# Constant tables kept resident, and the sample's output projection and expert queries computed from tile 5's weight pieces

### Which function is being tuned?

```python
q, c_kv, k_pe, rq, rk, rv, rg = mixer_inputs(x, pos, ...)       # one norm, one joint projection
mla = softmax(q @ k.T * scale + causal) @ v                     # latent attention, 8 heads
inner = einsum('bihd,bjhd->bhij', q, k) * dmat                  # retention, dmat[i,j] = g**(i-j) for i >= j
o = inner @ v + (q @ R) * cross                                 # cross[i] = g**(i+1)
R = g**c * R + (k * k_dec).T @ v
h = x + concat(mla, silu(rg) * group_norm(o)) @ w_o             # output projection
xn = rms_norm(h, ffn_w)
q = xn @ w_peer_q                                               # 8 heads x 2 halves of 128
s1, s2 = q1 @ keys1.T, q2 @ keys2.T                             # 128 keys each
experts, g = top16 of the 256 sums of (top16 s1) + (top16 s2)   # per head, softmax gates
y = h + sum(g * gelu(xn . peer_u[experts]) * peer_v[experts])   # 128 experts of 16384 per token
```

### Which lines change?

`table` goes. The causal mask of the diagonal block (128 x 128) is resident and added to the scores by a TensorE product with the identity; the ffn weights are resident; the retention decay is split into a resident 0/1 triangle and row factors on keys and output, so that R's part of the output accumulates in the same PSUM region. The sample's output projection runs in tile 5 (`SHARE`) with each of that tile's output pieces, its queries with each of that tile's query pieces. `h`, `xn` and the queries (32 tokens) go to DRAM and come back behind tile 7. There only the search, the gates and the experts of the sample are left; the twelve piece loads are gone, and `LAST` spreads the same 142 slots differently. Two small buffers of the expert path are also folded into others.

```diff
-    return order + [(TILES, w) for w in range(O_0, PIECES)]
+    return order
...
-        LAST = [9, 9, 5, 3, 3, 3] + [3, 3] * H + [2, 2] + [58]
+        LAST = [5, 5] * H + [62]
...
 # SyncE, each tile
-                sp.dma_start(table[:], decay_in).then_inc(tile_in, 16)
-                load_mask(t)
-                    sp.wait_ge(sT_ready, B_TILES.index(t) + 1)
-                    sp.dma_start(table[:], ffn_w.partition_broadcast(P)).then_inc(ffn_in, 16)
-                if t not in B_TILES:
-                    sp.wait_ge(scores_ready, H * (t + 1))
-                    sp.dma_start(table[:], ffn_w.partition_broadcast(P)).then_inc(ffn_in, 16)
+                if t == SHARE:
+                    store_rest(h_rows, h_S, S_MADE["h"])
+                    store_rest(xn_rows, xn_S, S_MADE["xn"])
...
+                if t == SHARE:
+                    sp.wait_ge(rest_pq, H)
+                    sp.dma_start(pq_rows, pq_S.rearrange("p h j t -> p (h j t)")).then_inc(rest_queries_out, 16)
 # SyncE, behind tile 7
-            for w in range(O_0, PIECES):
-                load_piece(TILES, w)
-                if w == O_0 + 3:
-                    store_y(TILES - 2)
+            store_y(TILES - 2)
+            sp.wait_ge(acc_set, TILES)
+            sp.dma_start(h_cur[0:ST], h_rows).then_inc(rest_back, 16)
 # TensorE, tile 5: a second product with each piece
+                for c in range(DC):
+                    mm = pe.matmul(ps[:, 4 + s % 2, 256 + j * ST:256 + (j + 1) * ST], weights_of(SHARE, PQ_0 + s)[:, c, j * P:(j + 1) * P],
+                                   xnT_S[:, c], start=(c == 0), stop=(c == DC - 1))
 # TensorE, attention: the mask
+                    mm = pe.matmul(ps[:, 2 + t // 4, (t % 4) * P:(t % 4 + 1) * P], ident[:], causal[:], start=False, stop=True)
 # TensorE, behind tile 7
-                out(t, n, slots)
-                for s in range(H + 1):
-                    peer(t, s, n, slots)
+                pe.wait_ge(rest_back, 16 * 2)
+                for h in range(H):
+                    pe.wait_ge(keys_copied, H * t + h - 1)
+                    for a, kk in enumerate((k1T, k2T)):
+                        mm = pe.matmul(ps[0:n, 6 + h % 2, a * P:(a + 1) * P], pq_back[:, h, a, :], kk[:], start=True, stop=True)
+                    mm.then_inc(keys_ps, 1)
+                    slots()
+                    slots()
 # VectorE
-                do(dve.tensor_tensor, half(inT, 0), heads(bank(0), P), half(dec_in, 0), ALU.mult)
+                do(dve.tensor_tensor, half(inT, 0), heads(bank(0), P), over(upto[:], 1, [P, 4, P]), ALU.mult)
```

More of the change, by code:

```diff
@@ L38 @@
 GUESTS = tuple(t + 1 for t in HOSTS)
+SHARE = 5
+S_MADE = {name: i + 1 for i, name in enumerate(("x", "xT", "q", "q_copied", "q_latent", "mla", "h", "xn"))}
+S_IN_PSUM = {name: i + 1 for i, name in enumerate(("x", "q", "q_latent", "mix", "xn"))}
 EPS = 1e-6
@@ L127, in turn_order @@
     order = []
-    for t in range(TILES + 1):
-        order += [(t, j) for j in range(0 if t < TILES and t not in GUESTS else 1, 3)]
+    for t in range(TILES):
+        order += [(t, j) for j in range(1 if t in GUESTS else 0, 3)]
     return order
 def wide_order():
-    return [step for step in turn_order() if step != (TILES, 1)]
+    return turn_order()
 def square_order():
@@ L151, in square_order @@
         order.append((t, 4))
-    return order + [(TILES, 4)]
+        if t == SHARE:
+            order.append((TILES, 4))
+    return order
 TURN_NO, WIDE_NO, SQUARE_NO = numbered(turn_order()), numbered(wide_order()), numbered(square_order())
@@ L211, in hybrid_decoder_step @@
         k2T = sb("k2T", [P, P])
-        dec_cross = sb("dec_cross", [P, H])
+        dec_out = sb("dec_out", [P, H])
+        causal = sb("causal", [P, P])
+        upto = sb("upto", [P, P])
+        none = causal[:, 0:1]
         dec_k = sb("dec_k", [P, H])
@@ L400, in hybrid_decoder_step @@
         kpw8 = arena[:, 3744:4000]
-        root_s = (table[:, 0:288], table[:, 288:576], table[:, 576:864])
-        mla_s = qflat[0:ST, 0:512]
+        root_s = (lat[:, 0:288], latn[:, 0:288], th[:, 0:288])
+        h_S = kT[0:ST, :, 768:896]
+        mix_S = kT[0:ST, :, 896:1024]
+        xn_S = mix_S
+        mla_s, ret_S = mix_S[:, 0:4], mix_S[:, 4:8]
+        mixT_S = spare_v[:, 1024:1280].rearrange("p (c t) -> p c t", c=DC)
+        xnT_S = spare_v[:, 1280:1536].rearrange("p (c t) -> p c t", c=DC)
+        pq_S = spare_v[:, 1536:2048].rearrange("p (h j t) -> p h j t", h=H, j=2)
+        xn_back = resid[0:ST]
+        pq_back = xT[:, 0:4].rearrange("p c q -> p (c q)").rearrange("p (h j t) -> p h j t", h=H, j=2)
         Zs = kT[:, 0]
@@ L494, in hybrid_decoder_step @@
         pair_in = sem("pair_in")
-        s_mla_taken = sem("s_mla_taken")
         s_mix_out = sem("s_mix_out")
-        s_mix_in = sem("s_mix_in")
+        rest_in = sem("rest_in")
+        rest_T = sem("rest_T")
+        rest_pq = sem("rest_pq")
+        rest_out = sem("rest_out")
+        rest_queries_out = sem("rest_queries_out")
+        rest_back = sem("rest_back")
         s_pages_in = sem("s_pages_in")
@@ L537, in hybrid_decoder_step @@
         s_oT = sem("s_oT")
-        N_CONST = 14
+        N_CONST = 17
         PROJECT = [3, 3, 4, 4, 3, 3]
@@ L680, in front, with store_rest @@
                         load_pages(B_TILES.index(t + 1), w - PQ_0 - 2)
+                if t == TILES - 1:
+                    load_tile(TILES)
                 if t + 1 in HOSTS:
                     load_guest(t + 2)
+                if t == SHARE:
+                    sp.wait_ge(rest_pq, H)
+                    sp.dma_start(pq_rows, pq_S.rearrange("p h j t -> p (h j t)")).then_inc(rest_queries_out, 16)
+            def store_rest(rows, src, made):
+                sp.wait_ge(s_made, made)
+                sp.dma_start(rows.rearrange("t (c q) -> t c q", c=DC), src).then_inc(rest_out, 16)
             def load_guest(g):
@@ L788, in _ @@
             sp.wait_ge(R_stored, 16)
-            sp.wait_ge(s_mix_out, 16 * 2)
+            sp.wait_ge(s_mix_out, 16)
+            sp.wait_ge(rest_out, 16 * 2)
+            sp.wait_ge(rest_queries_out, 16)
             sp.wait_ge(pair_out, 32 * len(HOSTS))
@@ L847, in set_acc @@
                 n, place = (ST, place_s) if t == TILES else (P, place_p)
-                pe.wait_ge(h_moved, t + 1)
+                if t == TILES:
+                    pe.wait_ge(rest_back, 16 * 3)
+                else:
+                    pe.wait_ge(h_moved, t + 1)
                 if t:
@@ L873, in turn @@
             def turn(t, j, src, n):
[L875 to L878, removed]
+                pe.wait_ge(wide_ready, wide_no(t, j))
                 for c in range(DC):
@@ L905, in sample_piece, with turn_rest, rest_out_piece, rest_peer_piece @@
                 mm.then_inc(piece_done, 1)
+            def turn_rest(src):
+                for c in range(DC):
+                    mm = pe.transpose(ps[:, 6, c * ST:(c + 1) * ST], src[:, c, :], ident[0:ST, 0:ST])
+                mm.then_inc(s_in_psum, 1)
+            def rest_out_piece(w):
+                if w == O_0:
+                    pe.wait_ge(rest_T, 1)
+                i = w - O_0
+                for c in range(DC):
+                    mm = pe.matmul(ps[0:ST, 6 + i // 2, (i % 2) * PIECE:(i % 2 + 1) * PIECE], mixT_S[:, c], weights_of(SHARE, w)[:, c, :],
+                                   start=(c == 0), stop=(c == DC - 1))
+                mm.then_inc(piece_done, 1)
+            def rest_peer_piece(s, j):
+                if s == 0 and j == 0:
+                    pe.wait_ge(rest_T, 2)
+                for c in range(DC):
+                    mm = pe.matmul(ps[:, 4 + s % 2, 256 + j * ST:256 + (j + 1) * ST], weights_of(SHARE, PQ_0 + s)[:, c, j * P:(j + 1) * P],
+                                   xnT_S[:, c], start=(c == 0), stop=(c == DC - 1))
+                if j == 1:
+                    mm.then_inc(piece_done, 1)
             def turn_guest(t):
@@ L936, in piece @@
                     guest_piece(t, w)
+                elif t == SHARE and O_0 <= w < PQ_0:
+                    rest_out_piece(w)
                 else:
@@ L1021, in retention_turn @@
             def retention_turn(t, n, banks):
-                for src, b in zip((rq, rk), banks):
+                for src, b in zip((rq, of_s(t, rk, kd)), banks):
                     for r in range(4):
@@ L1060, in qkv_and_retention @@
                 pe.wait_ge(v_ready, t + 1)
-                pe.wait_ge(R_ready, t + 1)
-                pe.wait_ge(kd_ready, t + 1)
                 for h in range(H):
                     a = 64 * (h % 2)
[L1065 to L1069, removed]
+                    mm = pe.matmul(ps[a:a + 64, 4, (h // 2) * 64:(h // 2 + 1) * 64], kd[:, h * 64:(h + 1) * 64],
                                    rv[:, h * 64:(h + 1) * 64], start=True, stop=True)
-                mm.then_inc(cross_ps, 1)
+                mm.then_inc(state_ps, 1)
                 slots()
+                pe.wait_ge(R_ready, 2 * t + 1)
```

(81 more changed lines are left out.)

149 lines of the change are left out of this document (74 added, 75 removed).

### Where does the old version spend its time?

The page is one execution under the profiler, slowest core; times in us unless marked ns, Lnnn a source line. Parts: engine busy times, 40 slices in busy tenths (PEclk is TensorE's granted clock), DMA queues, the critical chain, the costliest instruction groups (busy, mean ns, idle before and its releaser), DMA issues.

```text
span 3719.7 us, 37700 instructions
## 1 busy us (share of the span) xinstructions
PE 2468.1 (66%) x11828; PEld 1309.4 (35%) x11828; DVE 2459.1 (66%) x8388; ACT 433.8 (12%) x980; POOL 2134.3 (57%) x2118
## 2 busy tenths in 40 slices
PE   6677555878655777595655666595665677577646
PEld 5643133644331334362232233372332234223200
DVE  4686657767677775856567755856667766857642
ACT  1102000112101221111000110111100110000000
POOL 0146644555646655546655666546665666578765
PEclk8787667898877778797777777797877788766667
DMA  6489889998999989999999999999999999999998
GB/s 239 176 308 352 325 317 369 368 353 310 358 381 369 351 325 366 375 341 380 374 401 354 389 353 394 384 330 379 372 411 373 384 366 395 366 411 374 346 364 332
DMA packets 373386, 1321.87 MB, mean 355 GB/s; under 512 B 60962, under 2 KB 72418, under 8 KB 352962
## 3 DMA queue, kind: packets, MB, share of 16 engines
q0 software_dynamic: 304128, 1107.43, 78.2%
q1 hardware_dynamic: 69058, 212.03, 14.9%
HBM read 1311.41 MB, written 7.88 MB: 355 GB/s over the span
## 4 chain that ended last, share of the span: by engine, by line
PE 24%; issue 23%; DVE 22%; another core or an unknown queue 10%; DMA 9%; POOL 6%; SPq 4%; ACT 1%; DVEq 0%; ACTq 0%; POOLq 0%
DVE u_ring L1785 8%; PE ps L932 6%; PE ps L869 6%; DMA wbuf<-weights 4%; DMA v_ring<-down_rows,codesT 3%; POOL v_ring L824 3%; POOL u_ring L811 3%; DVE arena L1751 3%; PE ps L1132 2%; PE ps L922 2%; DMA u_ring<-up_rows,codes 2%; PE ps L1185 2%; SPq L712 1%; DVE idx L1751 1%
## 5 line engine op out<-in xcount | busy, mean ns | idle before, releaser
L824 POOL DMA_INDIRECT v_ring<-down_rows,codesT x1056 | 1065.9, 1009 | 790.7 <-PE ps L869 366.0
L811 POOL DMA_INDIRECT u_ring<-up_rows,codes x1056 | 1067.2, 1011 | 782.7 <-issue 297.1
L1785 DVE CUSTOM_DVE_ANT_0 u_ring<-u_ring,xn 128x512 f32<-128x512 f32 x2112 | 1334.1, 686 | 245.4 <-DMA u_ring<-up_rows,codes 194.5
L869 PE MATMUL ps<-v_ring,Z 128*32 128x512 f32 x4096 | 994.7, 760 | 555.5 <-ACT Z L1366 210.9
L869 PEld LDWEIGHTS ps<-v_ring,Z 128*32 128x32 f32 x4096 | 148.7, 123 | 1074.3 <-issue 424.9
L1132 PE MATMUL ps<-xT,wbuf 128*128 128x128 f32 (+1 forms) x2176 | 344.1, 317 | 93.0 <-DMA wbuf<-weights 51.8
L1132 PEld LDWEIGHTS ps<-xT,wbuf 128*128 128x128 f32 x2176 | 313.4, 227 | 236.7 <-issue 160.6
L932 PE MATMUL ps<-wbuf,xT 128*128 128x256 f32 (+2 forms) x1184 | 302.0, 413 | 96.3 <-DMA wbuf<-weights 46.1
L932 PEld LDWEIGHTS ps<-wbuf,xT 128*128 128x128 f32 (+1 forms) x1184 | 235.6, 206 | 182.2 <-DMA wbuf<-weights 62.3
L1785 DVE DVE_READ_ACCUMULATOR2_ANT dots<- 128x1 f32 x2112 | 170.0, 80 | 1.4 <-issue 1.4
L1751 DVE MAX8 vals<-arena 128x8 f32<-128x128 f32 (+1 forms) x288 | 69.2, 280 | 127.2 <-ACT arena L1565 96.5
(11 more groups left out here) (337 smaller groups left out, 2475.4 us busy)
## 6 DMA issues: line engine op xcount, KB each, us to landing
wbuf<-weights SPq DMA_DIRECT2D x142, 1024.0 KB
u_ring<-up_rows,codes POOLq DMA_INDIRECT x1056
v_ring<-down_rows,codesT POOLq DMA_INDIRECT x1056
u_ring<-weights SPq DMA_DIRECT2D x8, 1024.0 KB, 14.7
v_ring<-weights SPq DMA_DIRECT2D x8, 1024.0 KB, 15.1
wbuf<-weights SPq DMA_DIRECT2D x9, 768.0 KB
resid<-x_prompt SPq DMA_DIRECT2D x8, 512.0 KB
table<-decay_in SPq DMA_DIRECT2D x8, 512.0 KB
```

The lines of the kernel that those rows point to most:

```text
L811: pool.indirect_dma_start(out=u_ring[:, i % U_RING, :], out_offset=None, in_=up_rows, in_offset=bass.IndirectOffsetOnAxis(ap=codes[:, t % ...
L824: pool.indirect_dma_start(out=v_ring[:, v % V_RING, :], out_offset=None, in_=down_rows, in_offset=bass.IndirectOffsetOnAxis(ap=codesT[:, t ...
L869: mm = pe.matmul(acc[q:q + 32, half, :], (Zs if t == TILES else Z)[:, at:at + GS], v_ring[:, v % V_RING, half * 512:(half + 1) * 512], sta ...
L1785: ins = dve.tensor_tensor_reduce(u, u, xn[:, t % 2, of], 1.0, 0.0, ALU.mult, ALU.add, into)
```

### How fast was the old version?

| | |
|---|---|
| median of three runs | 3712.1 us (3705.2 to 3716.93) |
| the profiled execution's own time, and its span | 3721.46 us, 3719.7 us |
| mean granted TensorE clock | 0.766 |
| busy: TensorE, VectorE, ScalarE, GpSimd | 2468.1, 2459.1, 433.8, 2134.3 us |
| bytes moved, mean rate | 1321.87 MB, 355 GB/s |
| chain that ended last | PE 24%, issue 23%, DVE 22%, unknown queue 10%, DMA 9%, POOL 6% |

### Did it help?

New time over old: 1.0093, so slower.

The changed kernel takes 3743.48 us (median of ten runs, 3726.83 to 3767.2) against 3711.67 us for the kernel before in ten runs: a ratio of 1.0093, 95% interval 1.0066 to 1.012. It is slower by 0.9%, where 3662 us was forecast. The profiled execution has a span of 3756.8 us, against 3719.7 us.

The account below looks back on a forecast made before the run. The prediction took byte transfer as the bound: 61 us for removed bytes, 56 us after a discount for early tiles, less some 6 us for tile 5, so 3712 - 50 = 3662 us, between 3630 and 3695.

Parts of the forecast that it names:

- What bounds the kernel here is the transfer of bytes: Whole kernel: DMA share 0.98 to 1.00 in two stretches, so removed bytes return as time and added TensorE work mostly hides.
- VectorE's waits for gathered rows of u: In the tail, VectorE's dot products stand idle for 110.4 us, 103.5 us of it for gathered rows of u.
- the 377 GB/s that the forecast read in the middle stretch: Rate in a middle stretch with DMA share 0.98, read as a sign that the transfer of bytes bounds the kernel.
- 61 us for the bytes: Removing 23.3 MB at 382 GB/s: 33 us in the tail, nearly whole, and 28 us over eight tiles; 56 us counted.
- "Some 6 us" for tile 5: Tile 5: a loss of some 6 us, as its weight pieces feed a second set of products.
- SyncE's queue also loses two waits per tile, which may help a little.: SyncE's queue, each tile: two waits ahead of weight pieces go, which may help a little; no size given.
- The strongest way to a slower end: Tile 5's longer chain starves the rings some 70 us and the shorter search exposes the sample's gathers: 3730 us; slower 0.05.

### Why was the prediction wrong?

The main cause of the slower time: the change moved TensorE work from places where it was hidden to places where the other engines wait for it. The sample's output and query products, 44.9 us of TensorE in the trace, went from the tail into tile 5's pieces; with seven of eight chunks of them left out the changed kernel's ratio fell from 1.0093 to 1.0033. Tile 5's stretch was 20.4 us longer with them, and no longer than before without them. The remaining 0.3% is put down to the retention's products with R, which moved behind a wait for VectorE and alternated with others: with these back ahead of the wait as well, the ratio is 1.0006 (0.9977 to 1.0036). That second part is argued, since this interval overlaps with that of 1.0033 (1.0003 to 1.0063).

- **"What bounds the kernel here is the transfer of bytes", from a DMA share of 0.98 to 1.00.** This is the step that failed. Loads cut by 22.4 MB in the kernel before, with every wait and instruction kept, gave 0.9984 (0.9953 to 1.0014). The two DMA queues together still filled 92.5% of the span, against 93.1% with these bytes: a share that stands with and without the bytes does not tell a bound from slack. (The gathers, 84% of the bytes, were cut in no run.) A reading that fits, though no run isolates it: the rings let gathers run ahead, and the pace comes from the fixed order in which each engine's program mixes slots with the tile's own steps. VectorE's waits for gathered rows of u, which the forecast read in the tail as the sign of it, were 194.5 us over the whole kernel before, 5% of the span. The Trainium skill, "Perfetto Trace Analysis", section "Identifying the Most-Contended Engine", calls the occupancy of the sixteen engines misleading and goes by the bytes moved; its section "Engine Utilization" gives a peak of 358 GB/s for a core, which by its part "Roofline" a core that is active alone may exceed up to about 120%. The runs agree with the warning: the 377 GB/s that the forecast read in the middle stretch are 105% by that figure, which leaves open whether the queues are full there, and the cut loads settled that the bytes removed were not on the path.
- **61 us for the bytes, 33 of them in the tail "nearly whole".** The count of bytes was right: 23.3 MB less a little, 21.8 MB measured. Their price was nil as far as can be measured, at most 0.5%. The tail went from 604.0 to 598.1 us, and the kernel before with that tail emptied of the pieces and of most of the sample's products had a ratio of 0.999 (0.9957 to 1.0023). Less to carry left that stretch as long.
- **"Some 6 us" for tile 5.** The forecast let a second set of products feed on tile 5's pieces and counted them as mostly hidden. The mechanism was named, the size was not: tile 5's stretch from attention to the end of the search grew by 20.4 us, since each output and query piece counts as done only when the sample's product has run as well. Of this 6.9 us lie ahead of VectorE's second add to the residual, which waits for the output pieces (its two waits there grew from 19.4 to 26.3 us), and 13.5 us behind it, in the norm and the search, for which ScalarE copies the queries piece by piece. The forecast went by the 49.0 us that the query products took in the tail (256 records of 128 products, which it called 256 products). In the tail nearly all of this had hidden: with seven of eight chunks of the products and the pieces gone there, the kernel before was no faster that could be measured (0.999). That says nothing of tile 5.
- **Nothing for the retention.** The forecast went by bytes and did not look at the order of TensorE's products. Moving the decay out of the table put eight products with R into the serial stretch between VectorE's decayed products and the next transposes: 9.84 us instead of 3.47 us in tile 0, 29 us more over eight tiles in the stretch around it. Running the same products in two runs took 5.48 us in tile 0, and 19 of the 29 us went (12 in a second kernel with that order); with the products back ahead of the wait, 3.47 us and again 19.
- **"SyncE's queue also loses two waits per tile, which may help a little."** No run shows a gain from it: the changed kernel with both of TensorE's additions changed back or cut lacks these waits too, and its ratio was 1.0006.
- **The strongest way to a slower end** was named as tile 5's chain starving the rings, 3730 us. That is where most of it was lost, and the DMA share there did fall from 0.98 to 0.90. But the cause is TensorE's products, not the stores and waits of SyncE and ScalarE, which stayed in when the products were cut; and the shorter search did not leave the end exposed (the tail took 598.1 us, 604.0 before). A chance of 0.05 for any slower time was too little for a forecast in which no run had yet shown that bytes bind.

Left open: whether the mask products cost a little (without them 1.0102, 1.0031 to 1.0173), and how much of the retention's 29 us reaches the end of the kernel. As the bytes may be worth up to 0.5%, another cost of that size could also hide behind them.

### What carries over to other kernels?

A busy share of 98% does not show that the bytes in a queue are the bound: where rings let transfers run ahead, cut the bytes alone and keep the waits, and see whether the time follows. Sharing a loaded weight between two users saves the load but puts the second user's products ahead of whoever waits for the piece; they are paid for in that chain (letting the first user's result go out ahead of them was not tried here). Where work moves from one stage to another, price it by who waits for it in the new place, not by its busy time or by what it cost in the old one.

### What did the runs show of the hardware?

Eight products with 128 rows and eight with 64 rows took 9.84 us when they alternated and 5.48 us in two runs, in the same place of tile 0; the alternating ones start some 0.6 us one after the other (at 66.46, 67.05 and 67.66 us). The granted clock was 0.50, the level of 1.2 GHz, in both stretches. The Trainium skill, "TensorEngine Tiling (Array Packing)", section "Key Properties", says that a change of tiling mode drains TensorE; the two times fit that, and would put (9.84 - 5.48) / 14 = 0.31 us on each of the fourteen changes more. But alternating also made each product with R add to the part of PSUM that the product just before it had written, and no run separates the two.
